# Another order of the input projection and one common pool of weight slots in a decoder layer

### What does this kernel compute?

```python
def decoder_layer(x, pool_hist, conv_hist, start, attend, lp):
    h = rmsnorm(x, lp['g_mix_pre'])
    proj = h @ lp['w_in']                       # 2048 -> u 1024, q 1024, k 1024, v 1024
    ...
    q = rope(qkv[:, :, 0], pos); k = rope(qkv[:, :, 1], pos); v = qkv[:, :, 2]
    pooled = pool_mix(u, pool_hist, start, lp['w_pool'], lp['pool_scale'])
    attn = attend(q, k, v)                      # prompt: causal; decode: best 3 of 8 cache blocks
    mix = concatenate([pooled, attn], -1) @ lp['w_out']          # 2048 -> 2048
    x = x + rmsnorm(mix, lp['g_mix_post'])
    f, new_conv = conv_ffn(rmsnorm(x, lp['g_ffn_pre']), ...)     # 2048 -> 2 x 5632 -> 2048
    x = x + rmsnorm(f, lp['g_ffn_post'])
    return x, k, v, new_pool, new_conv
```

### What was edited?

The two u chunks no longer follow v. After the first v pair, two u pairs follow each further v pair, until the u chunks are through; the second v half is then the last chunk of the input projection. The steps of the decode attention, the pool inputs and the first prompt scores are placed anew in that order. The split ring has three pairs instead of four, the raw ring ten slots instead of eight. One table gives each of the 360 pairs its slot: 35 slots in all, each joining the pool when its earlier use ends; the nine last blocks of the transposed rows join block by block during the second v half (high and low parts now lie side by side in `hT[:, k, 0/1]`). Small buffers move: the gain of the last norm gets a place of its own and is loaded ahead of the last FFN chunk, the output `y` no longer lies over `x_res`, the new decode values enter through the transposing product of the decode outputs.

```diff
-RAW = 8
-RING = 4
+RAW = 10
+RING = 3
...
+STEPS = [(c, i) for c in range(4) for i in range(8)]
+STEPS += [(4, 0)] + [pair for i in range(4) for pair in ((4, i + 1), (6, 2 * i), (6, 2 * i + 1))]
+STEPS += [pair for i in range(2) for pair in ((4, i + 5), (7, 2 * i), (7, 2 * i + 1))]
+STEPS += [(4, 7)] + [(7, i) for i in range(4, 8)] + [(5, i) for i in range(8)]
+AT = {pair: s for s, pair in enumerate(STEPS)}
...
+SCORES_AT = {(4, 1): 0, (4, 3): 1, (4, 4): 2, (4, 6): 3}
+VALUES_AT = {(5, 0): 0, (5, 1): 1, (5, 3): 2, (5, 4): 3}
...
-SLOTS = {"page": 4, "h": 4, "wp": 2, "kT": 4, "v": 4, "raw": RAW, "mix": 2}
-FILL_AFTER = {"page": 4, "h": 12, "wp": 16, "kT": 23, "v": 31, "raw": 31, "mix": 31}
...
+H_OWN = 7
...
+        w_slots = {("raw", i): w_raw[:, i] for i in range(RAW)}
+        w_slots |= {("page", i): page[:, i] for i in range(QUAD)}
+        w_slots |= {("h", k): h_reg[:, k * 2 * XC:k * 2 * XC + 2 * NB] for k in range(H_OWN, KT)}
+        w_slots |= {("a", i): a_reg[:, 4096 + i * 2 * NB:4096 + (i + 1) * 2 * NB] for i in range(4)}
+        w_slots |= {("kT", i): a_reg[:, i * 2 * NB:(i + 1) * 2 * NB] for i in range(4)}
+        w_slots |= {("v", i): v_slots[:, i] for i in range(QUAD)}
...
+        def lo_at(s):
+
+            return s - RING + 1.5
...
+        joins = {("raw", i): -1 for i in range(RAW)}
+        joins |= {("page", i): AT[5, 3] + 1 for i in range(QUAD)}
+        joins |= {("h", k): AT[5, k // 2] + 1 for k in range(H_OWN, KT)}
+        joins |= {("a", 0): AT[5, 4] + 1, ("a", 3): AT[5, 4] + 1.2, ("a", 1): P_MIX + 1, ("a", 2): P_MIX + 1}
+        joins |= {("kT", i): P_MIX + 2 * (NH - 3) + 2 for i in range(4)}
+        joins |= {("v", i): P_MIX + 2 * NH + 2.5 for i in range(4)}
+        free_at, loads, slot_of = dict(joins), {slot: [] for slot in w_slots}, []
+        for s in range(PAIRS):
+            usable = [slot for slot in w_slots if s < PAIRS - len(w_slots) or slot[0] != "a"]
+            slot = min(usable, key=lambda name: (free_at[name], -1 if not loads[name] else loads[name][-1]))
+            slot_of.append((slot, len(loads[slot]), loads[slot][-1] if loads[slot] else None))
+            assert s < RAW or free_at[slot] < s - RING - 1
+            loads[slot].append(s)
+            free_at[slot] = max(lo_at(s), group_at(s)[0] if group_at(s) else 0)
...
             def load(s):
...
+                (group, i), turn_no, before = slot_of[s]
+                if before is not None:
+                    sp.wait_ge(lo_ready, before + 1)
...
+                elif group == "h":
+                    sp.wait_ge(pair_used, AT[5, i // 2] + 1)
...
-            for s in range(P_MIX):
-                c, i = divmod(s, 8)
+            for s, (c, i) in enumerate(STEPS):
...
                 if IN_CHUNKS[c] in "kv":
                     key_value_pair(s, c, i)
```

More of the change, by code:

```diff
@@ L59 @@
 QUADS = PAGES // QUAD
-SCORES_AFTER = (3, 9, 11, 15)
-VALUES_AFTER = (9, 12, 15)
-KEYS_AT = {(3, 4): (0,), (3, 5): (1,), (3, 6): (2,), (3, 7): (3,), (4, 0): (4, 5), (4, 1): (6, 7)}
 IN_CHUNKS = ("k", "k", "q", "q", "v", "v", "u", "u")
 P_MIX = len(IN_CHUNKS) * KT // 2
[L75 to L79, removed]
+STEPS = [(c, i) for c in range(4) for i in range(8)]
[5 more added lines that the diff above has]
+VALUES_AT = {(5, 0): 0, (5, 1): 1, (5, 3): 2, (5, 4): 3}
+KEYS_AT = {(3, 5): (0,), (3, 6): (1,), (3, 7): (2, 3), (4, 0): (4, 5), (4, 1): (6, 7)}
+KEY_BANKS = (0, 1, 4, 7, 4, 7, 4, 7)
+GROUPS_AT = {(0, 1): ("k", (0,)), (0, 3): ("k", (1, 2)), (0, 5): ("k", (3, 4)), (0, 7): ("k", (5,)), (1, 1): ("k", (6,)),
+             (1, 3): ("k", (7,)), (4, 2): ("v", (0,)), (4, 3): ("v", (1,)), (4, 5): ("v", (2,)), (4, 6): ("v", (3,)),
+             (5, 1): ("v", (4,)), (5, 2): ("v", (5,)), (5, 4): ("v", (6,)), (5, 6): ("v", (7,))}
+EVICT_NEW_AT = {(1, 0): 0, (1, 4): 1, (4, 7): 4, (5, 7): 5}
 MIX_BY_ROWS = 12
@@ L142, in build @@
         u = at("u", [UROWS, NH * P], a_base, 7168)
[L143 to L146, removed]
+        gain_last = at("gain_last", [ROWS, D], a_base, 4096)
+        y = at("y", [ROWS, D], a_base, 6144)
+        o_dec = at("o_dec", [P, NH * P], a_base, 5120)
         h_base = nc.sbuf_base
-        hT_hi = sb("hT_hi", [P, KT, XC], F32R)
@@ L152, in build @@
-        hT_lo = sb("hT_lo", [P, KT, XC], F32R)
+        hT = sb("hT", [P, KT, 2, XC], F32R)
         assert nc.sbuf_base - h_base == 8 * KT * XC
[L154 to L172, removed]
+        h_reg = at("h_reg", [P, 2 * KT * XC], h_base, 0)
+        wp = at("wp", [P, NH, 2 * P], h_base, 0)
+        dT = at("dT", [P, NH, ROWS], h_base, 2080)
+        prob = at("prob", [ROWS, 2, SEQ], h_base, 0)
+        probT = at("probT", [P, 2, 4 * ROWS], h_base, 1024)
@@ new lines, in build @@
+        inv_sum = at("inv_sum", [ROWS, 2, ROWS], h_base, 1584)
+        x_res = at("x_res", [ROWS, D], h_base, 0)
+        g_sb = at("g_sb", [ROWS, 2, NB], h_base, 0)
+        f_hi = at("f_hi", [P, 2, CT, ROWS], h_base, 1024, F32R)
+        gain = at("gain", [ROWS, D], h_base, 2080)
+        x2 = at("x2", [ROWS, D], h_base, 2080)
+        mix_hi = at("mix_hi", [P, KT, ROWS], h_base, 4128, F32R)
+        mix_lo = at("mix_lo", [P, KT, ROWS], h_base, 5248, F32R)
+        h2_hi = at("h2_hi", [P, KT, ROWS], h_base, 4128, F32R)
@@ L175, in build @@
+        h2_lo = at("h2_lo", [P, KT, ROWS], h_base, 5248, F32R)
+        ext = at("ext", [P, CT, 2 + ROWS], h_base, 6368)
+        f_lo = at("f_lo", [P, 2, CT, ROWS], h_base, 6656, F32R)
+        assert 6656 + 2 * CT * ROWS <= H_OWN * 2 * XC
         dec_x = sb("dec_x", [P, KT, DL])
@@ L231, in build @@
         ps = ctx.enter_context(nc.psum_tensor("ps", [P, 8, NB], F32))
-        raw_in = {slot: sem("raw_in_%s%d" % slot) for slot in FFN_SLOTS}
+        w_slots = {("raw", i): w_raw[:, i] for i in range(RAW)}
[4 more added lines that the diff above has]
+        w_slots |= {("v", i): v_slots[:, i] for i in range(QUAD)}
+        raw_in = {slot: sem("raw_in_%s%d" % slot) for slot in w_slots}
         xT_loaded = [sem(f"xT_loaded{i}") for i in range(8)]
@@ L280, in plan, with own_bank @@
             complete[name] = signal
+        def own_bank(c):
+            return {2: 5, 3: 6, 6: 6, 7: 7}[c]
         plan("row_sums", 5)
-        for c, kind in enumerate(IN_CHUNKS):
-            end = (pair_used, 8 * c + 8)
-            if kind in "kv":
+        for c in range(4):
+            end = (pair_used, AT[c, 7] + 1)
+            if c < 2:
                 for t in range(4):
                     plan(("in", c, t), t, end if t == 3 else None)
-                n = IN_CHUNKS[:c].count("k") + IN_CHUNKS[:c].count("v")
-                plan(("in", c, 4), 4 if n % 2 == 0 else 7, (dec_used, 4 * n + 4))
-            else:
[L291 to L309, removed]
+                plan(("in", c, 4), 4 if c == 0 else 7, (dec_used, 4 * c + 4))
+            else:
+                plan(("in", c), own_bank(c), end)
+        for h in range(NH):
+            plan(("kT", h), KEY_BANKS[h])
+        plan(("qT", 0), 5)
+        plan(("qT", 1), 6)
+        plan("s_dec", 5, (quad_used, QUADS))
+        for c in (4, 5):
+            for t in range(4):
+                plan(("in", c, t), t, (pair_used, AT[c, 7] + 1) if t == 3 else None)
+            plan(("in", c, 4), 4, (dec_used, 4 * c - 4))
@@ new lines, in build @@
+        plan(("in", 6), own_bank(6), (pair_used, AT[6, 7] + 1))
+        plan("kT_new", 7)
+        plan(("in", 7), own_bank(7), (pair_used, AT[7, 7] + 1))
+        plan("s_new", 6)
+        plan("pT_dec", 5)
+        plan("pT_new", 6)
+        plan(("o_dec", 0), 5, (quad_used, 2 * QUADS))
+        plan(("o_dec", 1), 6, (quad_used, 2 * QUADS))
+        for a in range(2):
+            plan(("dT", a), 7)
+            plan(("pool", a), 7)
+        plan(("s", 0), 5)
+        plan(("s", 1), 6)
+        work = ["oT_dec"]
@@ L391, in split_rows_lo, with group_at @@
             dve.drain().then_inc(h2_ready, 1)
-        def raw_slot(s):
[L395 to L399, removed]
+        def lo_at(s):
+            return s - RING + 1.5
+        def group_at(s):
+            if s >= P_MIX or IN_CHUNKS[STEPS[s][0]] not in "kv":
+                return None
+            c, i = STEPS[s]
+            kind = IN_CHUNKS[c]
+            g = (c % 4) * 4 + i // 2
+            at_pair = [AT[pair] for pair, (k, groups) in GROUPS_AT.items() if k == kind and g in groups]
+            return at_pair[0] + 1, (8 if kind == "v" else 0) + g + 1
+        joins = {("raw", i): -1 for i in range(RAW)}
[12 more added lines that the diff above has]
+            free_at[slot] = max(lo_at(s), group_at(s)[0] if group_at(s) else 0)
+        a_done = max(loads["a", i][-1] for i in range(4)) + 1
+        def raw_slot(s):
+            name, turn_no, _ = slot_of[s]
+            return raw_in[name], turn_no, w_slots[name]
         def raw(s):
@@ L409, in load @@
             def load(s):
[L410 to L424, removed]
-                    sp.wait_ge(*complete["oT_dec"])
[L426 to L430, removed]
```

(190 more changed lines are left out.)

94 lines of the change are left out of this document (29 added, 65 removed).

### What did one profiled run look like?

One profiled execution on the slowest core, in us unless ns is written; L12 is line 12 of the kernel. 1 busy time (PEld: TensorE's weight loads), 2 busy tenths in 40 slices (PEclk: granted clock), 3 DMA queues, 4 the chain that ended last, 5 costly groups with the idle time before them and its releaser, 6 DMA issues.

```text
span 783.1 us, 10029 instructions; the slowest of 8 cores (774.7 to 783.1 us)
## 1 busy us (share of the span) xinstructions
PE 735.7 (94%) x3592; PEld 471.3 (60%) x3592; DVE 552.4 (71%) x596; ACT 471.8 (60%) x597; POOL 173.1 (22%) x165
## 2 busy tenths in 40 slices
PE   4989998999999989998699999999999999999995
PEld 3667785777776646774355566665656655454543
DVE  4843338312631637875889999999998998888796
ACT  6812127411441635675588787787878777676774
POOL 0003308042221301000024331505124040404040
PEclk9999999999999969998899999999999999999999
DMA  9834637369657778999999999999999999999992
GB/s 259 282 124 136 182 114 232 132 195 325 205 178 228 218 253 271 335 326 325 334 316 338 318 339 327 330 335 313 338 310 341 325 331 333 320 337 318 339 339 106
DMA packets 59288, 215.43 MB, mean 275 GB/s; under 512 B 7069, under 2 KB 7069, under 8 KB 58902
## 3 DMA queue, kind: packets, MB, share of 16 engines
q1 hardware_dynamic: 53704, 194.49, 76.2%
q0 software_dynamic: 5392, 20.29, 8.6%
q10 hardware_dynamic: 144, 0.02, 0.0%
HBM read 213.43 MB, written 1.34 MB: 274 GB/s over the span
## 4 chain that ended last, share of the span: by engine, by line
PE 56%; DMA 21%; DVE 7%; issue 6%; ACT 3%; DVEq 2%; SPq 1%; POOL 1%; POOLq 1%; ACTq 1%
PE ps L484 16%; PE ps L486 16%; PE ps L485 16%; DMA w_raw<-pairs 9%; DVE w_lo L1063 5%; DMA region_a<-xT 3%; DMA spare_wp<-pairs 3%; DMA spare_kT<-pairs 2%; DMA spare_h<-pairs 2%; ACT w_hi L808 2%; DMA region_k<-vcache,idx 2%; PE ps L521 2%; DVEq L1353 1%; POOL region_k L1399 1%; PE ps L579 1%
## 5 line engine op out<-in xcount | busy, mean ns | idle before, releaser
L1063 DVE TENSOR_TENSOR w_lo<-w_raw,w_hi 128x1024 fp32r<-128x1024 f32 x168 | 211.1, 1271 | 167.6 <-ACT w_hi L808 163.1
L808 ACT ACTIVATE w_hi<-w_raw 128x1024 fp32r<-128x1024 f32 x168 | 176.6, 1059 | 190.2 <-PE ps L486 153.3
L484 PE MATMUL ps<-w_hi,h_hi 128*70 128x512 f32 x352 | 141.1, 401 | 6.3 <-DVE w_lo L1063 5.6
L484 PE MATMUL ps<-w_hi,hT_hi 128*128 128x512 f32 (+1 forms) x320 | 131.8, 412 | 14.6 <-DVE hT_lo L1085 10.4
L485 PE MATMUL ps<-w_lo,h_hi 128*70 128x512 f32 x352 | 139.0, 395 | 0.0
L486 PE MATMUL ps<-w_hi,h_lo 128*70 128x512 f32 x352 | 138.5, 393 | 0.0
L486 PE MATMUL ps<-w_hi,hT_lo 128*128 128x512 f32 (+1 forms) x320 | 128.5, 402 | 0.0
L485 PE MATMUL ps<-w_lo,hT_hi 128*128 128x512 f32 (+1 forms) x320 | 128.4, 401 | 0.0
L484 PEld LDWEIGHTS ps<-w_hi,hT_hi 128*128 128x128 f32 (+1 forms) x320 | 59.3, 185 | 42.9 <-issue 21.3
L484 PEld LDWEIGHTS ps<-w_hi,h_hi 128*70 128x70 f32 x352 | 49.2, 140 | 49.3 <-DVE w_lo L1063 21.3
L484 PE MATMUL ps<-w_hi,f_hi 128*70 128x512 f32 x176 | 70.3, 399 | 1.4 <-DVE w_lo L1063 0.9
(11 more groups left out here) (209 smaller groups left out, 958.1 us busy)
## 6 DMA issues: line engine op xcount, KB each, us to landing
w_raw<-pairs SPq DMA_DIRECT2D x168, 512.0 KB, 15.8
region_k<-pairs SPq DMA_DIRECT2D x40, 512.0 KB, 18.0
spare_h<-pairs SPq DMA_DIRECT2D x40, 512.0 KB, 18.2
spare_kT<-pairs SPq DMA_DIRECT2D x38, 512.0 KB, 19.3
region_v<-pairs SPq DMA_DIRECT2D x36, 512.0 KB, 18.6
spare_wp<-pairs SPq DMA_DIRECT2D x20, 512.0 KB, 18.6
spare_mix<-pairs SPq DMA_DIRECT2D x18, 512.0 KB, 18.8
region_a<-xT SPq DMA_DIRECT2D x8, 516.0 KB, 15.0
```

The costliest lines, as they stand in the source:

```text
L484: pe.matmul(out, hi, w[0], start=first, stop=False)
L808: act.activation(w_hi[:, s % RING], slot, ACT.Copy).then_inc(hi_ready, 1)
L1063: dve.tensor_tensor(w_lo[:, s % RING], raw(s), w_hi[:, s % RING].bitcast(F32), ALU.subtract).then_inc(lo_ready, 1)
```

### What were the times without the change?

| | |
|---|---|
| median of 3 runs | 785.49 us (784.2 to 786.25) |
| the profiled execution's own time | 784.93 us |
| its span (slowest core, core 1) | 783.1 us (the cores: 774.7 to 783.1) |
| TensorE matmul busy | 735.7 us, 94% |
| VectorE busy | 552.4 us, 71% |
| ScalarE busy | 471.8 us, 60% |
| mean granted TensorE clock | 0.978 |
| moved by DMA | 215.43 MB, mean 275 GB/s |

### Did it help?

Run time went up by 4.1%.

The changed kernel takes 817.13 us (median of 4 runs, 816.3 to 817.8) against 784.85 us for the kernel before on the same chip (median of 4 runs, one more than ahead of the prediction): a ratio of 1.0414, 95% interval 1.0391 to 1.0437. It is slower by 4.1%, where 768 us was forecast.

What follows compares the result with a forecast made beforehand. Transfers were taken to bind from about 300 us to the last weight pair; 6 MB brought early were worth 19 us, with up to some 40 us possible. The forecast was 768 us, 754 to 785, with no explicit sum of terms.

Steps and rivals of the forecast that it cites:

- A ring of three "should seldom bind": Split ring of three pairs: needs 1.2 us a pair plus hand-overs, under the 1.41 us a pair TensorE takes in the FFN.
- Bound by its transfers from 300 us.: From about 300 us to the last weight pair, transfers set the time, at 313 to 341 GB/s per slice.
- its 19 us: Before the FFN: transfers near 330 instead of about 225 GB/s for some 60 us bring 6 MB early, worth 19 us.
- 264 pairs from 1.58 to 1.41 us: Limit on the gain: 264 pairs can gain up to some 40 us before the splitting engines and TensorE bind.
- The decode softmax gets more pairs to hide behind.: Around the decode softmax: more pairs cover it; in the old order its stretch ran at 211 GB/s and clock 0.72.
- The out-projection with its pairs in place: Out-projection, at 0.74 clock in 360 to 380 us, starts with its weight pairs already there; no gain in us given.
- The other side: Evictions between splits leave three pairs too little slack: FFN pace 1.65 us a pair, kernel near 795 us; slower 0.13.

### Why was the prediction wrong?

The main cause: a split ring of three pairs. With only the ring set back to four (and the raw ring to eight, for room) the changed kernel took 0.9978 of the kernel before (0.9941 to 1.0014); with only the ring set to three the kernel before took 1.0319 (1.0219 to 1.0418); the whole change took 1.0414 on its own chip and 1.0527 on another. Where the short ring costs time is seen from the traces of the changed kernel there and of the one with a ring of four (on a third chip, where the kernel before took the same time): 12 us ahead of the first gate chunk of the FFN, 24 us in the 232 pairs from there to the last gate chunk, and 3 us behind it.

**A ring of three "should seldom bind".** This is the step that failed. High part, low part and products were summed to 3.6 us, over three pairs 1.2 us a pair, and the hand-overs between the engines were given no size, as if they had room below 1.41. The trace of the changed kernel gives the loop: ScalarE starts the high part of one pair at 506.30 us and that of the pair three places on, in the same buffer, at 510.46 us (one stretch, other lines left out).

```profile
506.30 1.06 ACT L828 ACTIVATE w_hi<-w_raw 128x1024 fp32r<-128x1024 f32 x1 [0.46 <-PE ps L518]
...
507.39 1.23 DVE L1081 TENSOR_TENSOR w_lo<-w_raw,w_hi 128x1024 fp32r<-128x1024 f32 x1 [0.29 <-ACT w_hi L828]
...
508.81 0.40 PE L516 MATMUL ps<-w_hi,h_hi 128*70 128x512 f32 x1
...
510.20 0.39 PE L516 MATMUL ps<-w_hi,h_hi 128*70 128x512 f32 x1
...
510.46 1.06 ACT L828 ACTIVATE w_hi<-region_k 128x1024 fp32r<-128x1024 f32 x1 [0.33 <-PE ps L518]
```

That is 4.16 us: 1.06 for the high part, 1.23 for the low part, 1.39 for six products 0.23 us apart (the forecast had 0.218 each, from products of another stretch), and about 0.5 us between them: 0.03 to VectorE, 0.19 to the first product, 0.26 back to ScalarE. A third of 4.16 is 1.39 us, just TensorE's own pace. A ring of three thus has no slack, and what ScalarE or VectorE does between two splits (evictions and the like, 0.4 to 0.7 us each) delays TensorE; a ring of four has one pair, 1.39 us, to ride it out. An FFN chunk of 24 pairs went from 34.0 to 36.4 us, which over the 232 pairs between the first and the last gate eviction is 352.7 us with three against 328.5 with four: 24 us. What TensorE's weight loads waited for low parts in 420 to 740 us (total us, times, longest), with three and with four:

```profile
PEld ps L516 <- DVE w_lo L1081: 54.2, 155, 2.1
```
```profile
PEld ps L516 <- DVE w_lo L1081: 4.8, 12, 2.0
```

**The start** was not seen. Three pairs are all that a ring of three lets the first loop split, and the fourth came after the rows' last squares: a wait of 12.0 us in place of 3.4. Splitting that pair early, with nothing else altered, took the changed kernel from 815.98 to 807.53 us, and this wait, 9.8 us there, to 2.5. With a ring of three in the old order nearly all of it was made up before the FFN: the first gate chunk came at 402.8 us, in the kernel before at 401.3 (on another chip).

**"Bound by its transfers from 300 us."** This failed too, and it is why the order brought nothing. The forecast took its 19 us from bytes that come early, 6 MB of them. In the kernel before the DMA engines were busy from there on, with 327 GB/s in 400 to 640 us (the slices lie between 310 and 341 GB/s, not from 313 up), but there TensorE ate at 1.41 us a pair, its own pace, from pairs that had already come: ScalarE waited for arriving pairs for 0.4 us. In the FFN it waited for them only in about the last 100 us, some 32 us in 640 to 760 us, with these first lines:

```profile
ACT w_hi L808 <- DMA w_raw<-pairs: 10.1, 22, 1.0
ACT w_hi L808 <- DMA region_k<-pairs: 5.5, 10, 1.0
ACT w_hi L808 <- DMA spare_h<-pairs: 4.9, 9, 0.9
```

In the new order with a ring of four no such wait is left. That fits the forecast's mechanism, earlier bytes and no wait for transfers, but it is not shown: that run was on another chip, where the kernel before took no longer and was not traced. What the order could give was mis-sized in any case. The forecast set 264 pairs from 1.58 to 1.41 us, up to some 40 us. The kernel before paid only 1.453 us on average over the 232 pairs measured (337.1 us); without the waits they took 328.5 us, so 9 us. Its own trace says the same: its chunks took 33.8 to 34.1 us up to 626 us and 35.9, 38.5 and 38.2 us behind that, some 10 us more together.

The early bytes did not last either. Up to 300 us the changed kernel moved 218 GB/s on average and the kernel before 204, some 65 against 61 MB; up to 400 us it was 231 against 234 GB/s, so 92 against 94 MB, and the lead was gone before the FFN began. In 300 to 360 us the changed kernel moved 239 GB/s with its DMA engines at a share of 0.78, where before moved 321; its loads waited there, up to 5.5 us at a time (before 3.6), for slots that VectorE or TensorE still read.

The stretch before the FFN did not shrink. Its products are the same, and in the kernel before TensorE was at matmuls for 370 of the first 400 us. The first gate eviction came at 402.9 us with the new order and a ring of four, in the kernel before at 401.3.

**"The decode softmax gets more pairs to hide behind."** The stretch named for it in the old order, 211 GB/s at a clock of 0.72 in 280 to 300 us, is not its stretch. In the trace of the kernel before, it lies at 205 to 221 us, where the granted clock was 1.00, and TensorE waited for nothing there:

```profile
L1155 DVE TENSOR_REDUCE gate<-s_dec x1: 2265/2265/2265, 205.7 to 205.7; 32x8 f32<-32x2048 f32 x1
L889 ACT ACTIVATE s_dec<-s_dec,dcol x1: 2008/2008/2008, 218.4 to 218.4; 32x2048 f32<-32x2048 f32 x1
```

The count of pairs rose, their length fell. In the old order 5.2 us v pairs followed it; in the new one u pairs of 1.4 us do, and TensorE waited there 9.6 us with three pairs in the ring and 7.2 us with four, against none. With the softmax cut to a sixteenth of its columns the wait fell to 4.5 us and the first gate chunk came 4 to 5 us earlier. After the 6.5 us wait, the longest, the granted clock was 0.50 in 240 to 250 us (1.2 GHz) and 1.00 again from 255 us on (2.4 GHz), 0.70 on average over 240 to 260 us. How much of the difference before the FFN each of these makes was not taken apart.

**The out-projection with its pairs in place** came true, but brought no time. Before, ScalarE waited 8.9 us for arriving pairs in 340 to 405 us; in the changed kernel it waited for none. Yet the output projection, from its first to its last product with a low part of its input, took 73.6 us (314.7 to 388.3) where it had taken 73.4 (300.3 to 373.7). The 100 matmuls at a clock of 1.00 in 360 to 380 us, where there had been 45 at 0.74, are in part this shift by 14 us; in 320 to 340 us there are 85 at 0.74, where there had been 118 at 1.00.

**The other side** was named, too little slack between evictions, but with a chance of 0.13. Its pace of 1.65 us a pair was too slow (1.52 measured), and its 795 us still too early: it had no term for the start.

### What carries over to other kernels?

Work out a ring's depth from the whole loop, every stage on the buffer plus every hand-over. The depth times the pace of the slowest engine should exceed this loop by at least the longest other job that a stage does in between: here, at a pace of 1.39 us and with jobs up to 0.7 us, three pairs left nothing over 4.16 us and four left 1.4 us. Only these two depths were measured. A pair of slots taken from such a ring to deepen the ring in front of it is a bad trade where the front ring already holds pairs that nobody has asked for. DMA engines busy at all times do not show that transfers set the time; look for who waits for a landing, and in which stretch.

### What was not expected of the hardware?

Matmuls of 512 columns with a new weight load each start about 0.23 us apart in the FFN, at a granted clock of 1.00:

```profile
507.42 0.39 PE L516 MATMUL ps<-w_hi,h_hi 128*70 128x512 f32 x1
507.65 0.39 PE L517 MATMUL ps<-w_lo,h_hi 128*70 128x512 f32 x1
507.88 0.39 PE L518 MATMUL ps<-w_hi,h_lo 128*70 128x512 f32 x1
508.11 0.40 PE L516 MATMUL ps<-w_hi,h_hi 128*70 128x512 f32 x1
```

Six of them, 1.39 us, are what the ring has to keep up with here.

The Trainium skill, "TensorE: Matmul & The Clock Gate", section "Wait — 56ns, not 53.3ns?", puts back-to-back matmuls of 512 columns 215.7 ns apart at 2.4 GHz. The 230 ns of this trace are 7% more.

The kernel before took 784.85 us on one chip and 775.3 and 775.5 us on two others, while the changed kernel took 817.13 and 815.98 us. Before waits for transfers in its last 100 us and the changed kernel does not; that the chips differ in how fast transfers come would fit. The changed kernel took in 329 GB/s in 480 to 720 us on the first chip and 333 GB/s on the chip of its repeat, with the DMA engines at a share of 1.00 on both. Whether this 1% makes the difference for the kernel before is not shown, as it was traced on the first chip only.
